# Four state buffers, other banks in the sample part, and the attention output transposed by SP's DMA

## The diff under test

The states of the samples get four buffers instead of three, and SP's loads and stores a new order for it. Several banks of the first products of tile 8 and of the first half are given out anew, and the transposes of `keys("p0")` stand earlier. The attention output is no longer transposed by TensorE and copied by ScalarE: SP issues a transposing DMA from three `on` buffers right into `catO`. The buffers `gv` of the spatial gate are laid out in another order in SBUF, the transposes of the mixer output (`mn_tr`) and ScalarE's copies behind them come one tile later, and five of them stand between output projections.

```diff
-    m.s0f = [at(4 * i, [128, 4, 256], F32) for i in range(3)]
+    m.s0f = [at(k, [128, 4, 256], F32) for k in (0, 4, 8, 14)]
     m.qTm = [at(12 + i, [128, 4, 128], BF16) for i in range(2)]
-    m.o_s = at(14, [128, 1024], F32)
+    m.o_s = at(0, [128, 1024], F32)
     m.s0b = [at(187, [128, 4, 256], BF16), at(185, [128, 4, 256], BF16)]
...
     m.attb = [at(189.4375, [128, 4, 128], BF16), at(188.4375, [128, 4, 128], BF16)]
-    m.on = [at(186.4375, [128, 1024], BF16), at(184.4375, [128, 1024], BF16)]
+    m.on = [at(k, [128, 1024], BF16) for k in (186.4375, 184.4375, 180)]
     m.catO = at(0, [128, NT, 8, 128], BF16)
-    m.gv = [at(137.3125 + 4 * t, [128, 1024], F32) for t in range(NT)]
+    m.gv = [at(137.3125 + 4 * i, [128, 1024], F32) for i in (0, 3, 4, 1, 2, 5, 6, 7, 8)]
     m.gln = at(203, [128, 1024], F32)
...
+def on_slot(t):
+
+    return 0 if t == 8 else (t + 1) % 3
+
+
 def ple_bank(t, db):
...
     ("al", "p0"): 1, ("la", "p0"): (2, 3, 4, 5), ("k", "p0"): (0, 1, 2, 3),
-    ("al", "s"): 4, ("la", "s"): (5, 0, 1, 2), ("k", "s"): (3, 4, 1, 2), ("q", "s"): (0, 3, 0, 3), ("v", 8): (5, 4),
-    ("al", "m0"): 5, ("la", "m0"): (5, 2, 1, 4), ("k", "m0"): (4, 3, 4, 3), ("q", "m0"): (4, 3, 4, 3),
+    ("al", "s"): 0, ("la", "s"): (1, 2, 3, 0), ("k", "s"): (4, 5, 1, 2), ("q", "s"): (0, 4, 0, 4), ("v", 8): (3, 5),
+    ("al", "m0"): 3, ("la", "m0"): (3, 5, 1, 2), ("k", "m0"): (4, 3, 4, 3), ("q", "m0"): (4, 3, 4, 3),
     ("al", "m1"): 3, ("la", "m1"): (5, 0, 4, 3), ("k", "m1"): (4, 3, 4, 3), ("q", "m1"): (4, 3, 4, 3),
...
-    def on_tr(t):
-        b = tr()
-        take(b, "ont", t)
-        pe.wait_ge(s.dve_gla, s.dve_gla.at("on", t, 3))
-        transposes(tb(b), [m.on[t % 2][:, j * 128:(j + 1) * 128] for j in range(8)]).then_inc(ps.mark("ont", t), 1)
-
...
             pe.wait_ge(s.ld_w[slot], s.ld_w[slot].at("o", db))
-            pe.wait_ge(s.act_gla, s.act_gla.at("catO", t))
+            pe.wait_ge(s.ld_on[on_slot(t)], s.ld_on[on_slot(t)].at(t))
             pe.wait_ge(s.act_sp, s.act_sp.at("catM", t))
...
     decay("p0")
-    keys("p0", 0, 1, 2, 3)
+    keys("p0", 0)
     kd_tr("p1", 1)
+    keys("p0", 1, 2, 3)
     kd_tr("p0", 0)
+    x_tr("m", 8, 0)
     kd_tr("p0", 1)
-    x_tr("m", 8, 0)
     state_u(0, 1, 2, 3, 4, 5, 6, 7)
...
             attention(t)
-        if t != 1:
-            on_tr(t - 2 if t > 1 else 8)
         state(t)
...
     gates_vg(1)
-    gates_vg(2)
-    on_tr(6)
-    gates_vg(3)
-    gates_vg(4)
-    on_tr(7)
-    for t in range(5, NT):
+    for t in range(2, NT):
         gates_vg(t)
...
         mixing(t - 1)
-        if t >= 3:
-            mn_tr(t - 3)
+        if t >= 4:
+            mn_tr(t - 4)
     mixing(8)
-    mn_tr(6)
-    for t in range(5):
+    for t in range(8):
         o_proj(t, 0, 1)
-    mn_tr(7)
-    mn_tr(8)
-    for t in range(5, 8):
-        o_proj(t, 0, 1)
+        if t < 4:
+            mn_tr(t + 5)
     o_proj(0, 2, 3)
...
                 used(s.pe_used, "qs", i - 2)
-            used(s.ld_st[i % 3], i)
-            nc.scalar.copy(out=m.s0b[i % 2], in_=m.s0f[i % 3]).then_inc(s.act_smp.mark("s0b", i), 1)
+            used(s.ld_st[i % 4], i)
+            nc.scalar.copy(out=m.s0b[i % 2], in_=m.s0f[i % 4]).then_inc(s.act_smp.mark("s0b", i), 1)
...
-    def cat_o(t):
-        src = bank("ont", t)[:].bitcast(BF16)
-        if t == 8:
-            used(s.dve_gla, "on", 8, 3)
-        elif t < 6:
-
-            for sl, i in ((0, 15), (1, 13), (2, 14)):
-                used(s.st_so[sl], i)
-        else:
-            used(s.dve_gla, "on", 8, 3)
-        nc.scalar.copy(out=m.catO[:, t, :, :], in_=src.rearrange("p (k j) -> p k j", k=8)).then_inc(
-            s.act_gla.mark("catO", t, drains=("ont", t)), 1)
-
...
             elif t == 1:
+                bank("o", 7, 1)
+                bank("la", "m1", 3)
+            elif t == 3:
                 used(s.st_spo)
-                bank("la", "m1", 3)
-                bank("o", 7, 1)
             nc.scalar.activation(out=m.gv[t][:, half * 512:(half + 1) * 512], in_=src[:], func=AF.Gelu_apprx_tanh,
...
         if t == 1:
-            bank("ont", 6)
+            used(s.ld_on[0], 5)
         if t >= 2:
...
     silu_r(0, 1)
-    cat_o(8)
     for t in range(8):
...
             ktok_copy(6)
-        if 1 <= t < 7:
-            cat_o(t - 1)
     for t in range(NT):
...
         square_v(t)
-        if t == 2:
-            cat_o(6)
-        if t == 4:
-            cat_o(7)
     gelu_u(0)
...
     for t in range(2, NT):
-        gelu_u(t)
         if t == 8:
             sample_vn()
+        gelu_u(t)
         mix_norm(t - 1)
-        if t >= 3:
-            cat_m(t - 3)
+        if t >= 4:
+            cat_m(t - 4)
     mix_norm(8)
-    cat_m(6)
-    cat_m(7)
-    cat_m(8)
+    for t in (5, 6, 7, 8):
+        cat_m(t)
     f_norm(0)
...
         elif t == 0:
-            bank("ont", 8)
-        elif t == 1:
             used(s.pe_used, "qs", 15)
             bank("kv", 14, 1)
-        else:
-            bank("ont", t - 2)
+        elif t >= 2:
+            used(s.ld_on[on_slot(t)], t - 3 if t > 2 else 8)
         for h in range(4):
...
             dve.wait_ge(s.dve_gla, s.dve_gla.at("rs", t))
-            nc.vector.scalar_tensor_tensor(out=m.on[t % 2][:, h * 256:(h + 1) * 256], in0=src, scalar=oss[:, 4 + h:5 + h],
+            nc.vector.scalar_tensor_tensor(out=m.on[on_slot(t)][:, h * 256:(h + 1) * 256], in0=src, scalar=oss[:, 4 + h:5 + h],
                                            in1=m.silur[t % 2][:, h * 256:(h + 1) * 256], op0=ALU.mult, op1=ALU.mult).then_inc(
...
         else:
-            bank("ont", 7)
+            used(s.ld_on[1 + t], 6 + t)
         for g in range(8):
...
             pool.wait_ge(s.act_dec, s.act_dec.at("dsm"))
-            s0 = m.s0f[i % 3]
+            s0 = m.s0f[i % 4]
             nc.gpsimd.tensor_tensor(out=s0, in0=s0, in1=m.dsm[:, :, i:i + 1].to_broadcast([128, 4, 256]),
...
     def state_in(i):
-        if i < 3:
+        if i < 4:
             filled("U", 15)
         else:
-            used(s.st_so[i % 3], i - 3)
-        load(m.s0f[i % 3], d.st0[i], s.ld_st[i % 3].mark(i, by=16))
+            used(s.st_so[i % 4], i - 4)
+        load(m.s0f[i % 4], d.st0[i], s.ld_st[i % 4].mark(i, by=16))
...
         used(s.dve_smp, "s0", i, 1)
-        load(d.sso[i], m.s0f[i % 3], s.st_so[i % 3].mark(i, by=16))
+        load(d.sso[i], m.s0f[i % 4], s.st_so[i % 4].mark(i, by=16))
...
+    def turn_on(t):
+
+        used(s.dve_gla, "on", t, 3)
+        if t == 8:
+
+            for i in (12, 13, 14, 15):
+                used(s.st_so[i % 4], i)
+        i = on_slot(t)
+        nc.sync.dma_start(out=m.catO[:, t, :, :], in_=m.on[i], transpose=True).then_inc(s.ld_on[i].mark(t, by=16), 16)
+
     def y_half(t, q):
...
         x_main(n)
-    state_in(0)
-    state_in(1)
-    state_in(2)
-    state_out(0)
-    state_out(1)
-    state_in(3)
-    state_in(4)
-    state_out(2)
-    state_in(5)
-    state_out(3)
-    state_in(6)
-    state_out(4)
-    state_in(7)
-    state_out(5)
-    state_out(6)
-    state_in(8)
-    state_in(9)
-    used(s.act_dec, "eq", "m1")
-    filled("la", "m1", 3)
-    row(m.ggla, d.g_gla, s.ld_ggla)
-    state_out(7)
-    state_in(10)
-    state_out(8)
-    state_out(9)
-    state_in(11)
-    state_in(12)
-    state_out(10)
-    state_out(11)
-    state_in(13)
-    state_out(12)
-    state_in(14)
-    state_in(15)
-    state_out(13)
-    state_out(14)
+    for i in range(4):
+        state_in(i)
+    for i in range(15):
+        state_out(i)
+        if 1 <= i < 13:
+            state_in(i + 3)
+        if i == 6:
+            used(s.act_dec, "eq", "m1")
+            filled("la", "m1", 3)
+            row(m.ggla, d.g_gla, s.ld_ggla)
     filled("kv", 15, 1)
...
     state_out(15)
+    for t in (8, 0, 1, 2, 3, 4, 5, 6):
+        turn_on(t)
     used(s.dve_gla, "silur", 7, 1)
...
     load(m.bT, d.b_sT, s.ld_wsm.mark(by=16))
-    used(s.dve_gla, "on", 7, 3)
+    turn_on(7)
     row(m.bln, d.b_ln, s.ld_bln)
     used(s.dve_sp, "Wblk")
-    used(s.dve_sp, "vn", 1)
+    used(s.dve_sp, "vn", 3)
     row(m.gffn, d.g_ffn, s.ld_gffn)
```

More of the change, by code:

```diff
@@ L1679, in sample_state @@
                 dve.wait_ge(s.pool_smp, s.pool_smp.at(i))
-                s0 = m.s0f[i % 3][:, 2 * hh:2 * hh + 2, :]
+                s0 = m.s0f[i % 4][:, 2 * hh:2 * hh + 2, :]
                 nc.vector.tensor_tensor(out=s0, in0=src[:].rearrange("p (a v) -> p a v", a=2), in1=s0, op=ALU.add).then_inc(
@@ L1686, in sample_out @@
             src = bank("o", 8, hh)
+            used(s.st_so[0], 12)
             nc.vector.tensor_copy(out=m.o_s[:, hh * 512:(hh + 1) * 512], in_=src[:]).then_inc(
@@ L2615, in sp_program @@
     y_last(GATE[1])
-    for i in (13, 14, 15):
-        used(s.st_so[i % 3], i)
+    for i in (12, 13, 14, 15):
+        used(s.st_so[i % 4], i)
     used(s.st_spo)
@@ L2728, in build_nc @@
             s.ld_w = [sig("ld_w%d" % i) for i in range(4)]
-            s.ld_st = [sig("ld_st%d" % i) for i in range(3)]
```

(4 more changed lines are left out.)

## The computation

```python
a = rmsnorm(h, g_mix)
q, k, v, r, alow, u, vg = split_cols(a @ w_in, IN_SIZES)
log_a = log_sigmoid(alow @ w_a2 + b_a) / 16
o, s_new = gla_recurrence(q, k, v, log_a, s0)   # S = exp(log_a) S + k^T v ; o = q S
o = rmsnorm(o, g_gla_norm) * silu(r)            # 1024 columns
u = gelu(u); vn = layernorm(gelu(vg), ...)      # 1024 columns
m = rmsnorm(u * (w_s @ vn + b_s), g_gmlp_out)
h = h + concat([o, m]) @ w_out
h = h + (silu(gate) * up) @ w_ffn_out           # gate, up = rmsnorm(h) @ w_ffn_in
h = h + rmsnorm(p @ w_ple) * sigmoid(rmsnorm(h) @ w_ple_gate)
# outputs: rmsnorm(h), the new states, and vn of the new tokens
```

## Where the time went without the edit

| what | value |
|---|---|
| device time, median of 3 runs (lowest to highest) | 2035.49 us (1836.77 to 2085.95) |
| the profiled execution's own time | 1835.44 us |
| span of its slowest core (all cores 1824.4 to 1834.4) | 1834.4 us |
| TensorE busy in the span | 1772.2 us (97%) |
| VectorE / ScalarE / GpSimd busy | 43% / 28% / 7% |
| TensorE busy in 240 to 300 us, its granted clock | 51.16 of 60 us, 0.94 |
| DMA share in 240 to 300 us | 0.61 |
| SP's transposes of 128x1024 in the tail, issue to landing | 14, median 3.3 us, longest 8.7 us |

### One profiled run, no edit

One profiled execution on the slowest core, in us unless ns is written; L12 is line 12 of the kernel. 1 busy time (PEld: TensorE's weight loads), 2 busy tenths in 40 slices (PEclk: granted clock), 3 DMA queues, 4 the chain that ended last, 5 costly groups with the idle time before them and its releaser, 6 DMA issues.

```text
span 1834.4 us, 26538 instructions; the slowest of 8 cores (1824.4 to 1834.4 us)
## 1 busy us (share of the span) xinstructions
PE 1772.2 (97%) x9916; PEld 944.6 (51%) x10012; DVE 787.0 (43%) x1215; ACT 514.1 (28%) x944; POOL 134.6 (7%) x139
## 2 busy tenths in 40 slices
PE   5899979999999999999999999999999999999997
PEld 3464535544544566555555556565656565644443
DVE  6555413834632521141515151515151515167886
ACT  5645324754720420000000000000000000006787
POOL 1001221214000000000000000000000000000000
PEclk9999999999999999999999999999999999999999
DMA  9941486074563273333434252424243333466422
GB/s 260 246 107 58 145 200 130 9 139 78 163 141 89 48 123 62 68 72 62 77 56 83 48 91 47 88 51 84 55 76 63 67 72 62 80 136 119 97 85 92
DMA packets 57269, 175.57 MB, mean 96 GB/s; under 512 B 17972, under 2 KB 19380, under 8 KB 53304
## 3 DMA queue, kind: packets, MB, share of 16 engines
q0 software_dynamic: 28960, 108.60, 34.3%
q1 hardware_dynamic: 27896, 64.74, 10.9%
q10 hardware_dynamic: 288, 0.52, 0.1%
HBM read 259.90 MB, written 18.87 MB: 152 GB/s over the span
## 4 chain that ended last, share of the span: by engine, by line
PE 89%; DMA 4%; ACT 2%; DVE 2%; issue 2%; SPq 0%; POOL 0%; DVEq 0%; ACTq 0%; POOLq 0%
PE pf L277 86%; DMA arena<-xp 2%; PE pf L282 1%; DMA arena<-st 1%; DMA arena<-w_k 1%; DVE arena L1810 1%; DMA sso<-arena 0%; DVE arena L1869 0%; PE pf L385 0%; ACT L1097 0%; ACT arena L1112 0%; PE pf L445 0%; PE pf L457 0%; SPq L2456 0%; ACT arena L1120 0%
## 5 line engine op out<-in xcount | busy, mean ns | idle before, releaser
L277 PE MATMUL pf<-arena 128*128 128x512 bf16 (+2 forms) x8808 | 1689.8, 353 | 23.1 <-ACT arena L969 8.6
L277 PEld LDWEIGHTS pf<-arena 128*128 128x128 bf16 x8904 | 865.9, 98 | 824.9 <-issue 39.4
L1859 DVE TENSOR_TENSOR arena<-pf,arena 128x384 bf16<-128x384 f32 x132 | 73.6, 558 | 606.9 <-PE pf L277 606.9
L1149 ACT ACTIVATE arena<-pf 128x384 bf16<-128x384 f32 x132 | 64.8, 491 | 894.5 <-PE pf L277 894.5
L1869 DVE TENSOR_TENSOR arena<-pf,arena 128x512 f32<-128x512 f32 x396 | 271.7, 691 | 65.0 <-DVE arena L1869 51.4
L2325 POOL DMA_DIRECT2D arena<-w_f x44 | 31.0, 704 | 673.3 <-PE pf L277 644.3
L282 PE MATMUL pf<-arena 128*128 128x128 bf16 x628 | 47.5, 229 | 19.1 <-DVE arena L1516 9.4
L282 PEld LDWEIGHTS pf<-arena 128*128 128x128 bf16 x628 | 41.3, 103 | 28.2 <-issue 22.7
L1829 DVE TENSOR_TENSOR arena<-pf,arena 128x512 f32<-128x512 f32 x36 | 24.7, 690 | 57.8 <-PE pf L277 57.7
L1516 DVE SCALAR_TENSOR_TENSOR arena<-arena 128x2048 bf16<-128x2048 f32 x17 | 39.9, 2351 | 18.5 <-ACT arena L879 18.4
L2368 POOL TENSOR_TENSOR arena<-arena 128x1024 f32<-128x1024 f32 x16 | 30.9, 1937 | 144.8 <-ACT arena L984 144.8
(11 more groups left out here) (170 smaller groups left out, 828.5 us busy)
## 6 DMA issues: line engine op xcount, KB each, us to landing
arena<-w_f POOLq DMA_DIRECT2D x44, 1024.0 KB, 12.0
arena<-w_f POOLq DMA_DIRECT2D x11, 2048.0 KB, 15.4
arena<-xm SPq DMA_DIRECT2D x18, 1024.0 KB, 11.6
arena<-w_tok POOLq DMA_DIRECT2D x8, 2048.0 KB, 25.2
arena<-xp SPq DMA_DIRECT2D x8, 1024.0 KB, 18.3
arena<-st SPq DMA_DIRECT2D x16, 512.0 KB, 5.1
sso<-arena SPq DMA_DIRECT2D x16, 512.0 KB, 3.2
arena<-w_out POOLq DMA_DIRECT2D x4, 2048.0 KB, 25.7
```

The lines of the kernel that those rows point to most:

```text
L277: mm = nc.tensor.matmul(o, lhsT=lhs(k), rhs=rhs(k), start=k == 0, stop=k == nk - 1)
L1149: nc.scalar.activation(out=m.sg[q % 2][:, 0:n], in_=src[:, 0:n], func=AF.Silu).then_inc(s.act_sg.mark(u, c, gi, drains=("f1", u, c, gi, 0) ...
L1859: nc.vector.tensor_tensor(out=m.hT[fb % 2][:, j, t0 * 128:t1 * 128], in0=src[:, 0:n], in1=m.sg[q % 2][:, 0:n], op=ALU.mult).then_inc(s.dve ...
```

## On the chip

New time over old: 0.9949, so faster.

The changed kernel takes 1827.18 us (median of 6 runs, 1825.26 to 1828.45). Against the kernel before it stands at 0.9949, with a 95% interval of 0.9937 to 0.9961: some 9.4 us less, where 17 were forecast (from the profiled execution of before, 1835.44 us, it is 8.3 us).

What follows compares the result with a forecast made beforehand. TensorE, busy for 97% of the span, was taken to bound the kernel; 9 + 4 + 4 = 17 us off the profiled 1835.4 us gave 1818 us, expected between 1809 and 1832 us.

Steps and rivals of the forecast that it cites:

- main term: Sample states: the fourth buffer lets loads go some 8 us earlier; 9 of 9.8 us of stop and slow matmuls gained.
- the third term of the sum: Moved banks, earlier key transposes, later mixer transposes and gate: shorter TensorE waits, 4 us counted as gained.
- the two short waits of before (1.4 and 1.3 us): TensorE waits of which the later mixer transposes and gate were to remove part.
- The second term: Attention output: nine transposes leave TensorE at 0.45 us each, 4.0 us gained in all.
- the copies which ScalarE lost: Attention output: ScalarE's copies were said to be off the path.
- The wait of 2.6 us for the copies of the first state: TensorE's wait for the first state's copies: the moved banks were to remove it, 2.6 us.
- The earlier key transposes: Key transposes placed earlier: were to remove part of 2.9 us of waiting.
- The risk that was named: Full DMA queues and SP's blocking transposes: 10 us of new waits, only the transposes saved, about 1841 us.

## Afterwards

### Why the prediction was right in its main term and wrong in the rest

The forecast was 1818 us, made of 9 us from the state loads, 4.0 us from the nine attention transposes, and 4 us from moved banks, key transposes and later mixer transposes. The kernel takes 1827.18 us, at 0.9949 of before, which is about half of the forecast gain. It lies in the stated range, 1809 to 1832 us, but that says little: one term of the sum came out as counted, one at less than half, and one with the other sign.

**The main cause of the gain is the fourth state buffer, with the loads that it lets SP issue earlier.** With three buffers and the old order of loads and stores in the otherwise changed kernel, the time was 1.0004 of the kernel before (0.9993 to 1.0016): the whole gain was gone, and TensorE's stop was back with 7.2 us. In the kernel before, ScalarE waited 50.3 us in all for state loads (36.2 to 54.0 over the eight cores), and once so long that the evictions behind it in its order were late and TensorE stood 7.48 us (5.2 to 11.5 us in all over the eight cores); with four buffers it waits 10.7 us (10.5 to 30.7), and TensorE at most 1.4 for those evictions. The stretch that holds the sample states went from 191.5 to 182.4 us. The forecast of 9 us for this step, idle time and the slow matmuls behind it, was right. Buffer and order were put back together, so the share of each is not known.

**The step that failed most is the third term of the sum, 4 us for moved banks, earlier key transposes and later mixer transposes: it held the last of these for a gain, and they cost 6 us.** It counted the two short waits of before (1.4 and 1.3 us) and not what the late transposes hold: the mixer output has two buffers, and a transpose one tile later keeps one of them a tile longer. ScalarE's square of the next tile but one then waits for TensorE, and everything behind it in ScalarE's order is late. In the middle of the loop this is hidden, since TensorE does not wait for ScalarE there; at its end it does, 5.2 us for the cast of the sample rows and 1.0 us for the last gelu, and 32 matmuls behind the wait took 9.70 us instead of 7.07 on the slowest core (8.5 to 9.8 over all eight), with the granted clock near 0.7. With only these transposes and their copies put back in their old places the kernel took 1821.05 us, 0.9915 of the kernel before: 6 of the 9 us by which the changed kernel missed the forecast. A buffer's release was moved behind another engine's work, and the forecast looked at the waiter that this served alone.

**The second term was mis-sized: 1.8 us where 4.0 were counted.** The transposes were priced at 0.45 us each, which is right, but five of the nine stood where TensorE would wait anyway. Between a tile's attention products and its outputs VectorE masks the scores; with the transposes in that gap, TensorE was busy, and without them it waits 0.51 us. The two timelines show the same period, 9.11 us from one pair of gate products (x31 or x32) to the next, first before, then after:

```profile
322.04 7.07 PE L277 MATMUL pf<-arena 128*128 128x512 bf16 x31
328.95 0.39 PE L418 MATMUL pf<-arena 128*128 128x128 bf16 x4
329.17 0.61 PE L282 MATMUL pf<-arena 128*128 128x128 bf16 x8
329.62 0.60 PE L490 MATMUL pf<-arena 128*128 128x256 bf16 x4
...
331.15 7.07 PE L277 MATMUL pf<-arena 128*128 128x512 bf16 x31
```

```profile
310.00 7.07 PE L282 MATMUL pf<-arena 128*128 128x512 bf16 x32
316.91 0.39 PE L423 MATMUL pf<-arena 128*128 128x128 bf16 x4
317.13 0.60 PE L495 MATMUL pf<-arena 128*128 128x256 bf16 x4
318.24 0.27 PE L483 MATMUL pf<-arena 128*128 128x256 bf16 x1 [0.51 <-DVE arena L1641]
...
319.11 7.07 PE L282 MATMUL pf<-arena 128*128 128x512 bf16 x32
```

The 0.61 us line of eight transposes is gone, and a wait stands in its place. With the nine transposes put back on TensorE the part from the sample output to the first mixing took 160.5 us against 158.8; with the attention products put before the second gate product instead, so that the mask has that product's time, it took 155.9, and the period fell to 8.6 us on average. That the copies which ScalarE lost were worth nothing, as forecast, agrees with this: the whole stretch moved by the 1.8 us of TensorE's own four transposes.

**The moved banks gave next to nothing.** The wait of 2.6 us for the copies of the first state went, and TensorE then waited a little further on for the eviction of a transpose:

```profile
119.85 0.61 PE L287 MATMUL pf<-arena 128*128 128x128 bf16 x8
122.77 0.61 PE L287 MATMUL pf<-arena 128*128 128x128 bf16 x8 [2.32 <-DVE arena L1500]
```

VectorE had the same work ahead of it in both cases. With three buffers and the old order put back beside the moved banks, the stretch with the sample states took 193.6 us, against 191.5 before. The first state product starts 1.3 us earlier on the median core. The earlier key transposes may have done this, but it was not tried alone, and among the changed kernel and its variants, which have the same code up to there, this start lies anywhere between 95.4 and 96.8 us (97.8 before); so how much of it is theirs is not shown.

**The risk that was named did not come.** It was that SP's transposes and the state traffic block what stands behind them. SP's nine transposes landed in a median of 3.1 us. Three of the nine, issued while weight loads were under way, took 14.9, 29.6 and 16.8 us on the slowest core, but on no core did an engine wait for any of them. The mixer's small tables, which SP loads around the last of them, came late for VectorE in both kernels (it waited 14.9 to 17.9 us before and 17.6 to 20.2 us after), and TensorE did not stand for that. The Trainium skill, in "VectorE: DVE Perf Modes", section "The three transpose paths", gives 390 ns for a 128x128 bf16 transpose on TensorE and 1309 ns by the DMA crossbar; this case's traces agree that TensorE is the quicker one, but eight in a row took it 0.45 us, and SP's transfer of all eight 3.1 us.

### What to carry to other kernels

Before work is taken off the engine that bounds a kernel, look at what that work was covering: if a wait for another engine ends just behind it, only the remainder is gained. When a consumer is moved later, follow the buffer that it frees to whoever writes it next, and that engine's order to its end; a lag that is harmless inside a loop is paid at the first place where the bounding engine needs the lagging one. And a deeper buffer pays where a load waits for a store and a whole engine's order stands behind that load.

### What the runs showed of the hardware

Waits of one length did not have one price. In the kernel with the mixer transposes put back, TensorE waits 2.82 us behind the last mixing on all eight cores. On four of them the granted clock stayed at 1.00; on the other four it fell to about 0.5 over the 2 us behind the wait (its two levels are 1.2 and 2.4 GHz), and the way from the last mixing to the feed-forward part took 88.9 to 89.2 us instead of 87.6 to 87.7. In the changed kernel the wait of 5.2 us, with 1.0 us more just behind it, lowered the clock on all eight cores (0.50 to 0.69 from 494 to 501 us), and the 32 matmuls that followed lost between 1.4 and 2.8 us. So where a wait can be that short, one core's trace does not tell what it costs; look at all of them.
